# Input norm of a streaming encoder layer: squares of two token groups added on VectorE, one ones-product in place of eight

### Which function is being tuned?

```python
def rmsnorm(x, g):
    xf = x.astype(jnp.float32)
    y = xf * lax.rsqrt(jnp.mean(xf * xf, axis=-1, keepdims=True) + EPS)
    return (y * g.astype(jnp.float32)).astype(x.dtype)

def half_swiglu(x, g, w_in, w_out):          # D_MODEL 1024, D_FF 2816
    h = rmsnorm(x, g)
    gate, up = jnp.split(h @ w_in, 2, axis=-1)
    return x + 0.5 * ((jax.nn.silu(gate) * up) @ w_out)
```

### What does the change do?

For groups 3 and 4, VectorE adds the eight tiles of squares, in float32 (`sqf`) and at the last addition into a bfloat16 tile (`sqg`); a single ones-product takes `sqg`. `STATS` for these groups moves from steps 10, 11 and 15, 16 to steps 12 and 17, `ROOTS` from 11 and 16 to 12 and 17, and `NORMED` from 12, 13 and 17, 18 to 13, 14 and 18, 19. Three additions come after VectorE's product of step 10 (15), four after that of step 11 (16). Groups 0 to 2 keep the eight products. The squares of group 4 wait for the additions of group 3 in place of its products.

```diff
-STATS = {0: [(1, range(8))], 5: [(2, range(8))], 10: [(3, range(4))], 11: [(3, range(4, 8))],
-         15: [(4, range(4))], 16: [(4, range(4, 8))]}
-ROOTS = {5: 2, 11: 3, 16: 4}
-NORMED = {6: [(2, range(4))], 7: [(2, range(4, 8))], 12: [(3, range(4))], 13: [(3, range(4, 8))],
-          17: [(4, range(4))], 18: [(4, range(4, 8))]}
+SUMS = {10: [(3, range(1, 4))], 11: [(3, range(4, 8))], 15: [(4, range(1, 4))], 16: [(4, range(4, 8))]}
+STATS = {0: [(1, range(8))], 5: [(2, range(8))], 12: [(3, [7])], 17: [(4, [7])]}
+ROOTS = {5: 2, 12: 3, 17: 4}
+NORMED = {6: [(2, range(4))], 7: [(2, range(4, 8))], 13: [(3, range(4))], 14: [(3, range(4, 8))],
+          18: [(4, range(4))], 19: [(4, range(4, 8))]}
...
+    sqf, e = at("sqf", [128, GW], F32, e)
+    sqg, e = at("sqg", [128, GW], BF16, e)
...
+    SQ1 = signal("input_squares_summed")
...
+            pe.wait_ge(CO, "ones")
+            if k == 1 and g >= 3:
+                pe.wait_ge(SQ1, g, KC - 1)
+                pe.wait_ge(LN, 1, g - 2)
+                T.matmul(ps[:, bk, 0:n], lhsT=cb[:, 0, :], rhs=sqg[:, 0:n], start=True, stop=True).then_inc(*ST(1, g, KC - 1))
+                return
             t = sqx[kc] if k == 1 else sqt[kc % NSQ]
-            pe.wait_ge(CO, "ones")
...
-                if g:
+                if g == NG - 1:
+                    act.wait_ge(SQ1, g - 1, max(kc, 1))
+                elif g:
                     act.wait_ge(ST, 1, g - 1, kc)
...
                     if f == 1 and qi == 0:
+                        for x, kcs in SUMS.get(FIRST.index((j, g)), []):
+                            for kc in kcs:
+                                dve.wait_ge(SQ, 1, x, kc)
+                                if kc > 1:
+                                    dve.wait_ge(SQ1, x, kc - 1)
+                                if kc == KC - 1 and x > 3:
+                                    dve.wait_ge(ST, 1, x - 1, KC - 1)
+                                V.tensor_tensor(out=sqg[:] if kc == KC - 1 else sqf[:], in0=sqx[0][:] if kc == 1 else sqf[:],
+                                                in1=sqx[kc][:], op=ALU.add).then_inc(*SQ1(x, kc))
                         for x, kcs in NORMED.get(FIRST.index((j, g)), []):
```

### Where does the old version spend its time?

The page is one execution under the profiler, slowest core; times in us unless marked ns, Lnnn a source line. Parts: engine busy times, 40 slices in busy tenths (PEclk is TensorE's granted clock), DMA queues, the critical chain, the costliest instruction groups (busy, mean ns, idle before and its releaser), DMA issues.

```text
span 1462.3 us, 23261 instructions; the slowest of 8 cores (1459.7 to 1462.3 us)
## 1 busy us (share of the span) xinstructions
PE 1428.3 (98%) x8282; PEld 782.0 (53%) x8282; DVE 631.9 (43%) x1191; ACT 386.6 (26%) x636; POOL 170.2 (12%) x247
## 2 busy tenths in 40 slices
PE   5999999999999998998999999999999999999999
PEld 1445555555555555555777555555555555555554
DVE  3245325322522396565666444493262262243235
ACT  3440110111011355655555222342101101101110
POOL 3000000000000016553000000361000000000000
PEclk9999999999999999999999999999999999999999
DMA  9806330132011232215211631307304104200015
GB/s 225 176 15 94 42 58 17 26 62 44 1 27 33 80 152 75 24 27 86 41 30 30 184 90 30 80 1 123 65 15 73 33 12 73 44 1 1 1 35 203
DMA packets 44048, 88.81 MB, mean 61 GB/s; under 512 B 25536, under 2 KB 27136, under 8 KB 42656
## 3 DMA queue, kind: packets, MB, share of 16 engines
q0 software_dynamic: 17648, 55.48, 21.9%
q1 hardware_dynamic: 26288, 31.84, 6.7%
HBM read 114.97 MB, written 18.38 MB: 91 GB/s over the span
## 4 chain that ended last, share of the span: by engine, by line
PE 91%; DVE 3%; ACT 2%; POOL 2%; issue 2%; DMA 1%; SPq 0%; DVEq 0%; ACTq 0%; POOLq 0%
PE ps L432 43%; PE ps L451 22%; PE ps L511 4%; PE ps L650 4%; PE ps L641 4%; PE ps L603 4%; PE ps L667 3%; PE ps L616 2%; DVE hT L840 2%; PE ps L570 1%; PE ps L534 1%; PE ps L414 1%; DMA X<-xin 1%; POOL Vb L1119 1%; POOL kT L1118 1%
## 5 line engine op out<-in xcount | busy, mean ns | idle before, releaser
L432 PE MATMUL ps<-hT,ring 128*128 128x448 bf16 (+1 forms) x3520 | 660.5, 349 | 9.2 <-DVE hT L840 8.6
L432 PEld LDWEIGHTS ps<-hT,ring 128*128 128x128 bf16 x3520 | 345.4, 98 | 322.2 <-issue 25.0
L854 DVE TENSOR_TENSOR Abuf<-ps,sl 128x448 bf16<-128x448 f32 (+1 forms) x220 | 134.4, 611 | 502.9 <-PE ps L432 483.1
L451 PE MATMUL ps<-Abuf,Wo 128*128 128x448 bf16 (+1 forms) x1760 | 330.9, 347 | 0.0
L720 ACT ACTIVATE sl<-ps 128x448 bf16<-128x448 f32 (+1 forms) x220 | 117.1, 533 | 742.9 <-PE ps L432 738.4
L451 PEld LDWEIGHTS ps<-Abuf,Wo 128*128 128x128 bf16 x1760 | 172.2, 98 | 151.0
L874 DVE SCALAR_TENSOR_TENSOR X<-ps,X 128x448 f32<-128x448 f32 (+1 forms) x320 | 195.4, 611 | 115.7 <-PE ps L451 114.0
L1074 POOL DMA_DIRECT2D ring<-wst x71 | 38.4, 545 | 985.1 <-PE ps L432 730.0
L840 DVE SCALAR_TENSOR_TENSOR hT<-X,colv,rstd 128x448 bf16<-128x448 f32 (+1 forms) x120 | 87.0, 752 | 23.9 <-ACT rstd L708 23.9
L511 PE MATMUL ps<-hT,ring 128*128 128x448 bf16 (+2 forms) x480 | 92.6, 342 | 2.9 <-DVE qT L893 2.9
L511 PEld LDWEIGHTS ps<-hT,ring 128*128 128x128 bf16 x480 | 46.4, 98 | 41.5 <-issue 4.1
(11 more groups left out here) (105 smaller groups left out, 803.1 us busy)
## 6 DMA issues: line engine op xcount, KB each, us to landing
ring<-wst POOLq DMA_DIRECT2D x63, 512.0 KB, 6.3
Wo<-wo POOLq DMA_DIRECT2D x12, 768.0 KB, 14.5
xsp<-X SPq DMA_DIRECT2D x5, 1792.0 KB, 5.8
X<-xsp SPq DMA_DIRECT2D x5, 1792.0 KB, 18.8
X<-xin POOLq DMA_DIRECT2D x6, 896.0 KB, 28.5
y_out<-X SPq DMA_DIRECT2D x6, 896.0 KB, 3.6
ring<-wst POOLq DMA_DIRECT2D x8, 384.0 KB, 8.1
Wo<-wo POOLq DMA_DIRECT2D x4, 512.0 KB, 18.9
```

The lines of the kernel that those rows point to most:

```text
L432: mm = T.matmul(ps[:, bk, 0:n], lhsT=w[:, kc, 128 * half:128 * half + 128], rhs=hT[:, kc, c0s[g]:c0s[g] + n], start=(kc == 0), stop=(kc == ...
L451: mm = T.matmul(ps[:, bk, 0:n], lhsT=Wo[qi % 2][:, jj, 128 * m:128 * m + 128], rhs=Abuf[:, jj, c0s[g]:c0s[g] + n], start=(jj == 0), stop=( ...
L854: V.tensor_tensor(out=Abuf[:, j - QUARTERS[qi][0], c0s[g]:c0s[g] + n], in0=ps[:, ffn_bank[f, kind, qi, a, b, 1], 0:n], in1=slt[i % 3][:, 0:n],
```

### How fast was the old version?

| what | value |
|---|---|
| median of 3 runs | 1463.26 us (1463.25 to 1464.83) |
| the profiled execution's own time | 1463.33 us |
| its span, slowest core (all cores) | 1462.3 us (1459.7 to 1462.3) |
| TensorE (PE) busy | 1428.3 us, 98% of the span |
| VectorE (DVE) busy | 631.9 us, 43% |
| ScalarE (ACT) busy | 386.6 us, 26% |
| chain that ended last | PE 91%, DVE 3%, ACT 2%, POOL 2%, issue 2%, DMA 1% |
| PE waiting for hT of L840, whole span | 8.6 us, 15 times |
| PE waiting for the squares of L693, whole span | 9.7 us in the first norm |

### What did the forecast say?

TensorE was taken to bound the stage, waiting for a new group's normed tiles. Later tiles, 5.1 us, and the lower clock, 3.4 us, made 1463.3 + 8.5 = 1471.8 us, between 1467.3 and 1473.6 eight times in ten.

### Did it help?

New time over old: 1.0052, so slower.

| | before | after |
|---|---|---|
| median of the runs made together | 1463.64 us | 1471.77 us |
| ratio after to before | | 1.0052, 95% interval 1.0041 to 1.0063 |
| the profiled execution's own time | 1463.33 us | 1471.58 us |
| span, slowest core (all cores) | 1462.3 us (1459.7 to 1462.3) | 1470.5 us (1466.6 to 1470.5) |
| PE busy | 1428.3 us | 1431.2 us |

The kernel became slower by 0.52%, which is 7.6 us (6.0 to 9.2). The ratio leaves out one execution of 1716.93 us, in which one die ran at a lower granted clock, so it is the better measure than the two medians, which differ by 8.1 us.

What follows compares the result with a forecast made beforehand.

Steps and rivals of the forecast that it cites:

- What bounds the stage: In the stage of groups 3 and 4, TensorE bounds the kernel and waits for the normed tiles of a new group.
- The removed products: Groups 3 and 4: 14 ones-products of 0.19 us go; in each group the first four give back 0.76 us.
- The date of the last tile: Group 3, repeated in group 4: the last normed tile's matmul starts 14.97 us behind step 11's end, 3.3 us later.
- group 2's 10.62 us: Groups 3 and 4: root's table load to last tile's matmul takes 10.62 us, as in group 2, three steps ahead.
- 2.5 us a group: Groups 3 and 4: the 3.3 us later matmul less 0.76 us of saved products, 5.1 us in all.
- The lower clock: Behind the waits of groups 3 and 4: granted clock 0.53 for 3.6 us, 1.7 us lost each, 3.4 us more.
- nothing later in the stage waits for a transfer: After groups 3 and 4: no later transfer wait absorbs the delay, so it reaches the end, 8.5 us in all.

### Why was the prediction right?

**The main cause.** The kernel lost 7.6 us because the normed tiles of groups 3 and 4 came later. In group 3, the matmul that needs the last of them started 15.05 us behind TensorE's end of step 11, where before it was 11.67 us, and TensorE waited; the lower clock that follows such a wait is part of the loss. With only the later dates, with eight products and no additions, the kernel was as slow as with the whole change (1472.6 us for 1471.8). With only the normed tiles put back by one step, and the rest of the change in place, it had the old time again (1464.2 us, ratio 1.000). The prediction gave 1471.8 us, and its range of 1467.3 to 1473.6 held the measured median of 1471.77 us.

**What bounds the stage.** The forecast said that TensorE bounds it and waits only for a new group's normed tiles. That held: the kernels whose last tile came 3 us later or more were slower by 4.8 us or more, and 14 additions on VectorE that delayed no tile cost nothing (1464.1 us for 1464.1).

**The removed products.** The forecast took the 14 products at 0.19 us each. With one product at the old date, and a sum cut to one addition, the kernel took 1461.2 us, 2.5 to 3.1 us less than before. The gain was there in the change too, inside a larger loss: counted from group 2's table load, step 11 ended 0.76 us earlier than before (23.08 us for 23.84), which is the four products of group 3 ahead of it.

**The date of the last tile.** The forecast followed one chain: four dependent additions of 0.7 us, a wait of 0.8 us for their sum, the product, the root, and then the 10.62 us that group 2 already takes from its root's table load to its last tile's matmul. It put that matmul 14.97 us behind the end of step 11; the trace after shows 15.05 us. The additions started 0.73 us apart, and the wait for the sum was 0.75 to 0.82 us. The Trainium skill (VectorE: DVE Perf Modes, the section on the TRN2 errata of SBUF sources) gives a float32 addition of N columns as (N + 151) / 0.96 ns, an estimate of 0.62 us for 448; the trace agrees, with 0.62 us. That leaves 0.1 us between the end of one addition and the start of the next, which waits for it.

The forecast took group 2's 10.62 us because the new dates stand three steps ahead of the tiles' use, as group 2's do. The length came out, 10.62 us, but not because of the three steps: group 3 took 10.62 us before the change as well, four steps ahead. What moved is the start, the root's table load, from 1.05 to 4.43 us behind the end of step 11.

Less the 0.76 us of the first four products, the forecast made 2.5 us a group of it, 5.1 us in all. The stretch around this stage, from group 2's table load to the first matmul on Wo, the output weights of the SwiGLU, bears it out: with the clock held at full, by spare matmuls while TensorE waits, it was 5.3 us longer than before (71.1 for 65.8).

**The lower clock.** The forecast added 3.4 us, the price of the half clock (1.2 of 2.4 GHz) seen behind group 2's waits, for both groups in full. The mechanism was right and the size too large: 2.3 us came back when TensorE was kept busy during the waits, and the granted clock then stayed at 1.00 where it had been 0.53. The mis-sized term is this one. The 1.7 us was read on the slowest core, where the half clock began only with the dense matmuls, so that all of it cost (0.53 over 3.6 us). On six of the eight cores of that same execution it had begun during the wait for group 2's tiles, and 0.9 to 1.2 us were lost. After the change it was so on seven cores behind group 3 and on all eight behind group 4: core 2 shows 0.89 in the waiting 4.1 us and 0.66 in the 3.7 us behind them, where the slowest core shows 0.99 and 0.53 in group 3. A slow matmul costs nothing while the next tile is not there: in group 4 of the slowest core one took 0.44 us in place of 0.35, and the next still started 0.59 us behind it.

So the forecast's sum was 8.5 us, 5.1 and 3.4, against 7.6 us measured by the ratio, and by the stretch 5.3 and 2.3. That the median of 1471.77 us lies within 0.1 us of the forecast is luck: the medians lie 8.1 us apart, half a microsecond more than the ratio gives, and the forecast started from 1463.3 us where before took 1463.64 us in the runs made together.

The Trainium skill (TensorE: Matmul & The Clock Gate, Part 1) says that a monitor sets this clock by how busy the engine has lately been, at half or full rate. The run with spare matmuls agrees: 21 matmuls in the 4.11 us of waiting and 1.00 behind them, 7 and 0.53 without. But the thin wait alone does not decide it. With only the later dates, five of the eight cores kept 1.00 behind group 4, with the same 7 matmuls in 4.11 us; the runs do not show why.

**Why the loss was not made good later.** The forecast said that nothing later in the stage waits for a transfer. What TensorE waited for, after the change, was always another engine, and the stretch's growth (7.6 us) is the kernel's growth (7.6 us).

### What carries over to other kernels?

Before taking work off the bounding engine, find the date at which its result must be there: 14 matmuls were worth 2.5 to 3.1 us, and a chain that ended 3.4 us later in each of two groups left the kernel 7.6 us slower in spite of them. On an engine that works in order, the place in the queue is a date of its own: the same normed tiles, put ahead of a product that waits for a table load and a Silu, came 2.3 us sooner behind the one product, and no cost of it shows in the time. Where the same pattern already runs somewhere in the kernel, as group 2's did, its rows give the length of the new chain. For the price of the clock look at all cores: the slowest one, which the forecast read, had paid the most.

### What did the runs show of the hardware?

- After the change TensorE did 7 matmuls in the last 4.11 us of waiting, and the granted clock then fell on all eight cores and in both groups (to 0.53 over 3.6 us on the slowest core, in group 3). With 21 matmuls in the same time it stayed at 1.00 on all eight, and 32 matmuls of no use made the stretch 2.3 us shorter.
- The same 7 matmuls in 4.11 us do not always bring the clock down: with only the later dates, it stayed at 1.00 behind group 4 on five of eight cores.
- When the half clock begins differs by core with the same instructions: in group 3 it lay almost wholly behind the wait on one core and partly inside it on the others (1.2 to 1.7 us lost).
- An addition of two bfloat16 tiles into bfloat16 took 0.39 us, as the row of the run with one addition shows; tiles of the same size added into float32 took 0.62 us in the change.

```profile
70.57 0.39 DVE L874 TENSOR_TENSOR sqg<-sqx,sqx 128x448 bf16<-128x448 bf16 x1 [0.35 <-ACT sqx L703]
```
```profile
70.57 0.62 DVE L876 TENSOR_TENSOR sqf<-sqx,sqx 128x448 f32<-128x448 bf16 x1
```
